# Gated unit in three fp32r products per plain fp32 one, in four column blocks, the 64-token tile first in plain fp32

## The diff under test

- The four 128-row tiles: each weight `w` and each row block `g` is split into a high part, its copy in fp32r, and a low part, the difference in fp32r. In place of one fp32 multiplication come three fp32r ones: high by high, high by low weight, low by high weight. ScalarE makes the high parts and VectorE the low ones; the low part of a weight is written over the weight.
- The loop is turned round: four blocks of 256 columns (value and gate side by side in one bank of 512) are outside, the four tiles inside. The weights of block b + 1 are split while block b is multiplied. A tile's norm can be finished only in the last block, so the four norms lie in that block; the statistics of its first 512 columns are taken in block 1.
- The 64-row tile goes first, in plain fp32, its norm behind it. It reads each weight before the low part overwrites it. It is transposed behind the first fp32r product.
- `Norm` gets an order of the tiles; the default order, which the other stages use, is as it was.

```diff
-    def __init__(self, nc, A, R, s, layer, which, ident, x, xT, base, turn_bank, logit_bank, router):
+    def __init__(self, nc, A, R, s, layer, which, ident, x, xT, base, turn_bank, logit_bank, router, order=tuple(range(NT))):
+        self.order, self.place_of = order, [order.index(i) for i in range(NT)]
...
-    def find_spread(self, v, link, i):
+    def half_stats(self, v, i, h):
         n = TILES[i][1]
-        for h in range(2):
-            ins = v.bn_stats(self.st[0:n, i, h, :], self.x[0:n, i, 512 * h:512 * h + 512])
+        return v.bn_stats(self.st[0:n, i, h, :], self.x[0:n, i, 512 * h:512 * h + 512])
+
+    def find_spread(self, v, link, i, halves=(0, 1)):
+        n = TILES[i][1]
+        for h in halves:
+            ins = self.half_stats(v, i, h)
         link(ins)
         v.bn_aggr(self.mv[0:n, i, :], self.st[0:n, i].rearrange("p h k -> p (h k)")).then_inc(self.stats, 1)
 
     def root_of(self, act, i):
         n = TILES[i][1]
-        act.wait_ge(self.stats, i + 1)
+        act.wait_ge(self.stats, self.place_of[i] + 1)
...
 def glu(nc, A, R, x, ident, w_in, x_in, weights, x_dram):
 
     with Scope(nc, "glu") as s:
-        gT = R(GT_S5, KT, NC_, CH)
+        split = Own(nc, "glu", F32R)
+        gT = R(GT_S5, KT, NC_ * CH)
+        g_lo = [split(f"g_lo{q}", GT_S5 + 4 * TOK * q, 4, TOK) for q in range(2)]
+        g_hi = [split(f"g_hi{q}", 40768 + 4 * SEQ * q, 4, SEQ) for q in range(2)]
         w = glu_weights(R)
+        w_lo = glu_weights(lambda off, n: split(f"w_lo_{off}", off, n))
+        hi_at = [28928 + 512 * k for k in range(8)] + [44864 + 512 * k for k in range(6)] + [23072 + 512 * k for k in range(2)]
+        w_hi = [[split(f"w_hi{q}_{k}", hi_at[8 * q + k], 512) for k in range(KT)] for q in range(2)]
         sg = R(38720, 2, 512)
         fv = R(39744, 2, 512)
         bank = s.banks()
-        names = ("full", "sig", "used", "fused")
-        full, sig, used, fused = (s.sem(n) for n in names)
-        jobs = [(i, h) for i in range(4) for h in range(2)]
-        NJ = len(jobs)
+        names = ("full", "sig", "used", "fused", "low_read", "w_high", "w_split", "g_high", "g_split")
+        full, sig, used, fused, low_read, w_high, w_split, g_high, g_split = (s.sem(n) for n in names)
+        NB = 4
+        JOBS = 2 + 4 * NB
         router, lgT = R(22784, KT, NG + NE), R(LGT_OFF, TOK, np_=NG + NE)
-        norm = Norm(nc, A, R, s, 0, 0, ident, x, R(13568, KT, TOK), 18176, bank[4:6], bank[6:8], router)
+        norm = Norm(nc, A, R, s, 0, 0, ident, x, R(13568, KT, TOK), 18176, bank[4:6], bank[6:8], router, order=(4, 0, 1, 2, 3))
         assert norm.end <= 22784
+
+        def columns(v, b):
+
+            return v.rearrange("p (v n) -> p v n", v=2)[:, :, 256 * b:256 * b + 256]
+
+        def both(v):
+
+            return v.rearrange("p (v n) -> p v n", v=2)
+
         with nc.Block() as block:
             @block.sync
             def _(sp):
@@ -848,96 +869,158 @@
             @block.vector
             def _(v):
                 link = Link(v, norm.dve)
+
+                def rows_low(i):
+                    v.wait_ge(g_high, 2 * i + 2)
+                    t = slice(P * i, P * i + P)
+                    for q in range(2):
+                        v.tensor_tensor(g_lo[q][:, :, t], gT[:, 4 * q:4 * q + 4, t], g_hi[q][:, :, t], ALU.subtract).then_inc(g_split, 1)
+
+                def weights_low(b, k):
+                    v.wait_ge(w_high, KT * b + k + 1)
+                    v.wait_ge(low_read, KT * (b // 2) + k + 1)
+                    v.tensor_tensor(columns(w_lo[k], b), columns(w[k], b), both(w_hi[b % 2][k]), ALU.subtract).then_inc(w_split, 1)
+
+                def last_rows(q):
+                    v.wait_ge(sig, q + 1)
+                    for e in range(2):
+                        r, b = slice(64 * e, 64 * e + 64), 2 * q + e
+                        v.tensor_tensor(fv[0:64, q, 256 * e:256 * e + 256], bank[q][r, 0:256], sg[r, q, 0:256], ALU.mult).then_inc(used, 1)
+                    v.wait_ge(used, 2 * q + 2)
+                    xs = x[0:64, 4, 512 * q:512 * q + 512]
+                    v.scalar_tensor_tensor(out=xs, in0=xs, scalar=ALPHA, in1=fv[0:64, q], op0=ALU.mult, op1=ALU.add).then_inc(fused, 1)
+                    v.wait_ge(fused, q + 1)
+                    if q == 0:
+                        link(norm.half_stats(v, 4, 0))
+                    else:
+                        norm.find_spread(v, link, 4, halves=(1,))
+
+                def fuse(b, i):
+                    j = 2 + 4 * b + i
+                    xs = x[:, i, 256 * b:256 * b + 256]
+                    v.wait_ge(sig, j + 1)
+                    v.tensor_tensor(fv[:, j % 2, 0:256], bank[j % 4][:, 0:256], sg[:, j % 2, 0:256], ALU.mult).then_inc(used, 1)
+                    v.wait_ge(used, j + 3)
+                    v.scalar_tensor_tensor(out=xs, in0=xs, scalar=ALPHA, in1=fv[:, j % 2, 0:256],
+                                           op0=ALU.mult, op1=ALU.add).then_inc(fused, 1)
+
+                rows_low(0)
+                for k in range(KT):
+                    weights_low(0, k)
                 v.wait_ge(x_in, 32)
-                for j, (i, h) in enumerate(jobs):
-                    xs = x[:, i, 512 * h:512 * h + 512]
-                    v.wait_ge(sig, j + 1)
-                    v.tensor_tensor(fv[:, j % 2], bank[(2 * j) % 4][:, :], sg[:, j % 2], ALU.mult).then_inc(used, 1)
-                    v.wait_ge(used, j + 1)
-                    v.scalar_tensor_tensor(out=xs, in0=xs, scalar=ALPHA, in1=fv[:, j % 2],
-                                           op0=ALU.mult, op1=ALU.add).then_inc(fused, 1)
-                    if h == 1:
-                        v.wait_ge(fused, j + 1)
-                        norm.find_spread(v, link, i)
-                        norm.invert(v, link, i)
-                        norm.scale(v, link, i)
-
-                v.wait_ge(sig, NJ + 1)
-                for h in range(2):
-                    r = slice(64 * h, 64 * h + 64)
-                    v.tensor_tensor(fv[0:64, h], bank[0][r, :], sg[r, NJ % 2], ALU.mult).then_inc(used, 1)
-                for h in range(2):
-                    xs = x[0:64, 4, 512 * h:512 * h + 512]
-                    v.wait_ge(used, NJ + h + 1)
-                    v.scalar_tensor_tensor(out=xs, in0=xs, scalar=ALPHA, in1=fv[0:64, h],
-                                           op0=ALU.mult, op1=ALU.add).then_inc(fused, 1)
-                v.wait_ge(fused, NJ + 2)
-                norm.find_spread(v, link, 4)
+                rows_low(1)
+                last_rows(0)
+                rows_low(2)
+                rows_low(3)
+                last_rows(1)
                 norm.invert(v, link, 4)
                 norm.scale(v, link, 4)
+                for b in range(NB):
+                    for i in range(4):
+                        if b + 1 < NB:
+                            weights_low(b + 1, 2 * i)
+                            weights_low(b + 1, 2 * i + 1)
+                        fuse(b, i)
+                        if b == 1:
+                            v.wait_ge(fused, 4 * b + i + 3)
+                            link(norm.half_stats(v, i, 0))
+                        if b == 3:
+                            v.wait_ge(fused, 4 * b + i + 3)
+                            norm.find_spread(v, link, i, halves=(1,))
+                            norm.invert(v, link, i)
+                            norm.scale(v, link, i)
 
             @block.scalar
             def _(act):
+                def rows_high(i):
+                    t = slice(P * i, P * i + P)
+                    for q in range(2):
+                        nc.scalar.copy(g_hi[q][:, :, t], gT[:, 4 * q:4 * q + 4, t]).then_inc(g_high, 1)
+
+                def weights_high(b, k):
+                    if b == 0 and k in (0, 4, 6):
+                        act.wait_ge(w_in[(0, 4, 6).index(k)], 16)
+                    if b >= 2 and k == 0:
+                        act.wait_ge(full, 4 * (b - 1))
+                    nc.scalar.copy(both(w_hi[b % 2][k]), columns(w[k], b)).then_inc(w_high, 1)
+
                 def sigmoid(j):
-                    act.wait_ge(full, j + 1)
-                    if j >= 2:
-                        act.wait_ge(used, j - 1)
-                    nc.scalar.activation(sg[:, j % 2], bank[(2 * j + 1) % 4][:, :], ACT.Sigmoid).then_inc(sig, 1)
-
-                for i in range(NT):
-                    sigmoid(2 * i)
-                    if i < 4:
-                        sigmoid(2 * i + 1)
-                    if i > 0:
-                        norm.turned(act, i - 1)
-                    norm.root_of(act, i)
-                    norm.normalise(act, i)
-                norm.turned(act, 4)
+                    if j < 2:
+                        act.wait_ge(low_read, KT * (j + 1))
+                    else:
+                        act.wait_ge(full, j - 1)
+                        act.wait_ge(used, j + 1)
```

(125 more changed lines are left out.)

## What the kernel has to compute

```python
def s5_mixer(x, h0, w_in, ..., d_skip, w_glu):
    ...
    g = jax.nn.gelu(y).astype(x.dtype)
    val, gate = jnp.split(g @ w_glu, 2, axis=-1)
    return val * jax.nn.sigmoid(gate), jnp.stack([hr, hi], axis=-1)

def deepnorm_residual(x, f, g, b):
    return layer_norm(DEEPNORM_ALPHA * x + f.astype(x.dtype), g, b)

def reference(...):
    ...
        xp = deepnorm_residual(xp, fp, ln_g[layer, 0], ln_b[layer, 0])   # fp, fs: from s5_mixer in layer 0
        xs = deepnorm_residual(xs, fs, ln_g[layer, 0], ln_b[layer, 0])
        xp = deepnorm_residual(xp, hier_moe(xp, *moe_par), ln_g[layer, 1], ln_b[layer, 1])
```

## The kernel as it stood

| what | before |
|---|---|
| median of three runs | 2723.19 us (2718.77 to 2724.69) |
| the profiled execution's own time | 2726.18 us |
| its span in the trace | 2724.4 us |
| TensorE (PE) busy | 2249.9 us, 83% |
| VectorE (DVE) busy | 1294.1 us, 48% |
| ScalarE (ACT) busy | 1096.4 us, 40% |
| mean granted TensorE clock | 0.90 of full speed |
| products of the four 128-row tiles, L912 | 256 records for 128 instructions, 113.5 us busy |

### One profiled run, no edit

The page is one execution under the profiler, slowest core; times in us unless marked ns, Lnnn a source line. Parts: engine busy times, 40 slices in busy tenths (PEclk is TensorE's granted clock), DMA queues, the critical chain, the costliest instruction groups (busy, mean ns, idle before and its releaser), DMA issues. The chain is left out here.

```text
span 2724.4 us, 33494 instructions
## 1 busy us (share of the span) xinstructions
PE 2249.9 (83%) x12281; PEld 1492.3 (55%) x12281; DVE 1294.1 (48%) x2417; ACT 1096.4 (40%) x2137; POOL 214.9 (8%) x278
## 2 busy tenths in 40 slices
PE   5899998999989779949774797698599997868871
PEld 3677777888767654533221687444266664433320
DVE  4766666666557942231113422577555553431115
ACT  5677877787740331201002322255255552200002
POOL 1011101111000000000001000000211210000001
PEclk9999999999989779959997898689899998969886
DMA  7744443454430750089996712000377773359994
GB/s 239 265 190 192 192 189 157 184 213 183 171 109 36 96 215 16 16 327 420 425 425 249 267 34 80 1 1 1 150 265 264 254 270 131 153 215 426 425 425 160
DMA packets 109685, 546.94 MB, mean 201 GB/s; under 512 B 35472, under 2 KB 43664, under 8 KB 74576
## 3 DMA queue, kind: packets, MB, share of 16 engines
q1 hardware_dynamic: 73568, 294.34, 28.9%
q0 software_dynamic: 25664, 227.55, 21.7%
q10 hardware_dynamic: 10320, 23.26, 2.3%
HBM read 502.21 MB, written 46.97 MB: 202 GB/s over the span
## 5 line engine op out<-in xcount | busy, mean ns | idle before, releaser
L1800 ACT COPY cc_rows<-cc_bank 64x512 f32<-64x512 f32 x512 | 298.0, 582 | 168.9 <-PE cc_bank L1705 135.2
L1768 PE MATMUL cc_bank<-cc_hi,cc_w_hi 128*128 128x512 f32 x768 | 331.9, 432 | 4.2 <-ACT cc_hid L1818 4.2
L1258 PE MATMUL moe_bank<-arena 128*64 128x512 f32 x1024 | 255.7, 657 | 63.4 <-DMA arena<-in_moe_w_gate_up 60.5
L1768 PE MATMUL cc_bank<-cc_hi,cc_w_lo 128*128 128x512 f32 x768 | 306.2, 399 | 0.0
L1258 PEld LDWEIGHTS moe_bank<-arena 128*64 128x64 f32 x1024 | 83.4, 151 | 232.8 <-issue 154.7
L1705 PE MATMUL cc_bank<-all_ident,cc_raw 128*128 128x128 f32 x1024 | 159.6, 280 | 47.2 <-DMA cc_raw<-in_cache_cmp_kv,cc_idx 27.2
L1705 PEld LDWEIGHTS cc_bank<-all_ident,cc_raw 128*128 128x128 f32 x1024 | 129.3, 144 | 87.5 <-issue 57.7
L1768 PEld LDWEIGHTS cc_bank<-cc_hi,cc_w_lo 128*128 128x128 f32 x768 | 146.5, 191 | 34.9
L1768 PEld LDWEIGHTS cc_bank<-cc_hi,cc_w_hi 128*128 128x128 f32 x768 | 147.5, 192 | 31.8 <-issue 11.2
L1310 DVE TENSOR_TENSOR arena<-arena,moe_bank 128x256 f32<-128x256 f32 x32 | 13.5, 421 | 307.3 <-ACT arena L1326 307.3
L1768 PE MATMUL cc_bank<-cc_lo_a,cc_w_hi 128*128 128x512 f32 x384 | 152.0, 396 | 0.0
(11 more groups left out here) (476 smaller groups left out, 4193.4 us busy)
## 6 DMA issues: line engine op xcount, KB each, us to landing
arena<-in_moe_w_gate_up SPq DMA_DIRECT2D x64, 2048.0 KB, 36.1
arena<-in_moe_w_down SPq DMA_DIRECT2D x64, 1024.0 KB, 39.1
y_rows<-arena ACTq DMA_DIRECT2D x32, 512.0 KB, 8.9
arena<-in_cache_win_kv SPq DMA_DIRECT2D x8, 1024.0 KB
out_s_win<-in_cache_win_kv SPq DMA_DIRECT2D x8, 1008.0 KB
arena<-in_kv_w SPq DMA_DIRECT2D x3, 2048.0 KB, 13.3
y_rows<-cc_hid SPq DMA_DIRECT2D x1, 4352.0 KB, 44.2
arena<-in_b_w_qg SPq DMA_DIRECT2D x1, 4288.0 KB, 23.9
```

The costliest lines, as they stand in the source:

```text
L1258: ins = pe.matmul(BG[q][r, :], xgT[q][:, k, r], weights.gate_up[j % RING][e][:, k, :], start=(k == 0), stop=(k == KT - 1))
L1768: ins = pe.matmul(BM[n][:, :], w[:, var, sp_, P * m:P * m + P], (lo[r] if x is lo else x[:, r])[:, var, :, :], start=(sp_ == 0 and i == 0) ...
L1800: ins = nc.scalar.copy(dst, src)
```

## Measured

New time over old: 0.9948, so faster.

| | before | after |
|---|---|---|
| median | 2720.81 us (six runs, 2716.94 to 2724.69) | 2708.13 us (six runs, 2702.86 to 2709.57) |
| ratio | | 0.9948, 95% interval 0.9937 to 0.9959 |
| span of the profiled execution | 2724.4 us | 2707.8 us |
| gated unit, from ScalarE's first instruction in it to its first one in routing | 147.7 us | 131.5 us |

The kernel is 12.7 us faster (0.5%), by the interval 11 to 17 us. The gated unit alone is 16.2 us shorter in the profile. In another set of runs on one chip the changed kernel took 2707.78 us (four runs) and the kernel before 2722.18 us (thirteen), 14.4 us apart, ratio 0.9939 (0.9923 to 0.9956).

A forecast was written before the change was run, and what follows sets the result against it. TensorE was taken to bound the gated unit; -22 + 2.5 + 2 - 1.5 + 1.5, near -18 us, gave 2705 us, range 2696 to 2714.

The forecast's parts named there:

- the products: Four large tiles: 384 fp32r multiplications (88 us) replace 256 plain fp32 records (111 us), taking away 22 us.
- The splits: Gated unit: first splits hide under the 64-row tile, those of later blocks under 5.5 us per product.
- The wait for the 64-row tile's norm: Gated unit's start: TensorE has only one 5.5 us product before that tile's transpose, so it waits about 2.5 us.
- The clock behind that wait: Gated unit: new TensorE waits may lower the granted clock, costing 1 to 3 us; 1.5 in the sum.
- The waits of the last block: Last block: each 5.5 us product is followed by a norm chain of about 7 us; TensorE waits some 2 us.
- The tail: Gated unit's end: loses two-piece gating, about 2 us, but transposes a full tile; 1.5 us off in the sum.
- The slower end: Fp32r work: waits leave the clock at 0.50 through much of it, losing 30 us, about 2735 us; slower 0.03.

## Review

### Why the forecast of a faster kernel was right, and where its sum was off

**The main cause.** The kernel became 12.7 us faster (2720.81 to 2708.13 us, ratio 0.9948, interval 0.9937 to 0.9959) because the row of multiplications of the four large tiles is shorter: 256 records of plain fp32 stood 0.43 us apart, 110 us together, and 384 fp32r multiplications stand 0.227 us apart, 87 us. With the new order kept and the products back in plain fp32 the kernel took 2724.03 us, against 2722.18 us for the kernel before on the same chip (ratio 1.0003), and its gated unit 148.0 us, against 147.7 before and 131.5 with the change. So the gain is the fp32r products, and the new order, the small tile first and the norms in one block, gains nothing by itself. What the fp32r products would give in the old order was not tried. One plain fp32 instruction takes 2 x 0.43 = 0.86 us and one fp32r 0.227 us, a factor of 3.8, so three for one saved a fifth of the row (87 for 110 us). The Trainium skill ("FP8 and Floating Point Precision", section "TensorE Precision Notes") says that true fp32 goes through the array in four passes. The factor of 3.8 is near that. With one pass for an fp32r product, an estimate from the page's figure has three passes for four, a quarter saved.

**The splits stay hidden, as forecast.** ScalarE works 17.9 us and VectorE 21.0 us on the weights' parts alone, and TensorE's list of waits has none for them: the first are made under the 64-row tile's product, the others under products of 5.4 us.

**The wait for the 64-row tile's norm, right in kind and size.** Forecast 2.5 us, seen 1.94 us. TensorE reached the transpose after one product, before the norm had ended. With the transpose one product later the gated unit took 127.7 us instead of 131.5.

**The clock behind that wait, right in size.** Forecast 1 to 3 us for all the new waits, from a fall seen behind a wait of some 5 us, without saying which of them would bring it. In the 7 us around the wait the granted clock was 0.76 on average, at 1.2 GHz for about 3 us of it: eight multiplications started 0.43 us apart instead of 0.23, 1.6 us lost with those at the edges. When the wait was taken away the clock stayed at 1.00 (2.4 GHz) there, and the stage was 3.9 us shorter: 1.94 of the wait, 1.6 of the clock behind it, and 0.3 of a last router product that ran at a better clock in that execution. All three profiles with the wait have the fall. The Trainium skill ("TensorE: Matmul & The Clock Gate", section "What's actually happening") calls the throttled state the default, which activity releases; the fall behind a wait of 1.94 us and its absence without the wait agree with it. Behind waits of 1.41 and 1.03 us in the last block the multiplications kept 0.23 us.

**The waits of the last block, right in size, with one more cause than was named.** Forecast some 2 us, seen 1.41 + 1.03 = 2.44 us. A norm chain of 7 us per tile was forecast, and the first tile's took 6.8 us from the sigmoid to the last operation. But from VectorE's first operation on one tile to its first on the next it was 6.3 us at the first tile and 7.6 us at the second, because from there on it is a loop through three engines: the transpose waits for the norm, ScalarE's copy waits for the transpose, a load of the square root's table (1.28 us) waits for the copy, and the next tile's root waits for the load, so VectorE stands 1.70 us. Without the swap of tables (the sigmoid in place of the square root) VectorE's wait fell to 0.36 us, its second round took 6.4 us apart from a wait for TensorE's product, and the second of TensorE's waits was gone; the stage took 129.0 us instead of 131.5, of which 0.7 us were the clock at its start. The Trainium skill ("ScalarE: Activation LUTs", sections "What ACT_TABLE_LOAD costs" and "Table sets: the hidden batching unit") gives about 1283 ns for the load and counts one per change of set; the trace agrees with 1.28 us, ten times in this stage before and after. The first of these sections adds a drain of about 1380 ns to each change; no such gap shows here: ahead of the second tile's root the copy ends at 1115.36 us, the load starts at 1115.38 and the root at 1116.67, and the measurement decides. The second section's advice to group functions by set bears on this loop of sigmoid and square root.

**The tail, the term that was mis-sized.** The forecast gave the tail 1.5 us back: two-piece gating gone, a full tile to transpose. From the last product's sigmoid to the next stage it was 14.25 us before and is 14.66 us now, 0.4 us longer instead of 1.5 shorter. The first half of the reason held: the norm chain fell from 9.38 to 7.30 us. But what follows the norm grew from 4.87 to 7.36 us, since a 128-row tile, not a 64-row one, is now the last through transpose, copy and router product, behind a wait of 2.9 us. The transpose still ran at a granted clock of 1.00 (before, at 0.50); the router product behind it ran at 0.50 and alone took 3.6 us. It took 1.9 us for the 64-row tile before, also at 0.50, and a 128-row tile's takes 1.9 us at 1.00, as in the last block. The forecast counted half a microsecond for the full tile, and this is the term that it had wrong.

**The sum.** The forecast took 22 us off for the products, though its own 111 less 88 are 23, and its terms add up to -17.5, which it rounded to -18. As measured, -23 (products), +1.9 and +2.4 (waits), +1.6 (clock) and +0.4 (tail) make -16.7, against the -16.2 us that the stage shows and the -18 of the forecast. The rest of 0.5 us is not taken apart. The forecast of 2705 us also had some luck: it started from 2723.19 us, but the kernel before took 2720.81 us over six runs. So the time was missed by 3.1 us, the gain (18 forecast, 12.7 measured) by 5.3.

**From 16.2 us in the stage to 12.7 us in the medians.** The interval of the whole reaches 17 us, and the other set of runs had 14.4 us, so the two agree. Part of the scatter was seen: the prompt attention, whose code the change doesn't touch, took 237.8 us in the first profile after and 234.3 us in a second execution of the same program. The four executions with an fp32r gated unit had 237.8, 234.3, 234.7 and 237.9 us, and all four a granted clock of 0.89 to 0.92 in the last 45 us; the two with a plain fp32 one had 234.5 and 234.6 us and a clock of 1.00 there. So a small cost of the change further down is neither shown nor excluded by these six executions, and what decides the clock there stays open.

**The slower end did not come.** It needed the clock at half speed through a third of the fp32r row; it was there for about 3 us.

### What to carry to other kernels

An fp32 product that bounds its stage can be split into three fp32r ones, which saves about a fifth of its time, if the high and low parts can be made on other engines under the products; read the price from the distance between starts, not from the busy time of a record (0.39 us here, at a pitch of 0.227). When the products get shorter, everything that was hidden under them must be priced anew: the place of each transpose that waits for a norm, and each loop through engines that now is longer than one product. Ask which piece ends the stage, and price all that stands behind its norm at the clock that the waits leave.

### What was not expected of the hardware

A wait of TensorE of only 1.94 us in an otherwise full row was followed, 1.7 us later, by about 3 us at half clock, in each of three executions, so that moving one small transpose made the stage 3.9 us shorter; waits of 1.41 and 1.03 us in the last block were not followed by any. And one and the same program's prompt attention took 234.3 us in one execution and 237.8 us in another, where the granted clock was low for longer, which is as much as the smaller terms of this study.
